# Float32 keys and values in a long fused kernel: cross-attention keys and values computed unsplit, the memory prepared early, two value groups moved into the attention

**Trace summary.** One profiled execution on the slowest core, in us unless ns is written; L12 is line 12 of the kernel. 1 busy time (PEld: TensorE's weight loads), 2 busy tenths in 40 slices (PEclk: granted clock), 3 DMA queues, 4 the chain that ended last, 5 costly groups with the idle time before them and its releaser, 6 DMA issues.

```text
span 2266.3 us, 34831 instructions
## 1 busy us (share of the span) xinstructions
PE 2187.9 (97%) x13959; PEld 1962.6 (87%) x13959; DVE 1744.1 (77%) x1924; ACT 1327.3 (59%) x1310; POOL 76.9 (3%) x160
## 2 busy tenths in 40 slices
PE   7999999999989999999999999999999999999997
PEld 5989988999989899989898888888888788888886
DVE  6769967874796456558864788888888888888887
ACT  3565435653535444444444777777777777777775
POOL 5002200000000000000000000000000000000000
PEclk9999999999999999999999999999999999999999
DMA  9647857656544366555253599999999999999995
GB/s 289 186 126 227 269 180 209 182 181 180 155 133 149 94 168 186 175 172 181 97 194 105 214 367 359 366 330 364 359 367 357 337 368 359 367 342 361 361 370 184
DMA packets 414875, 564.90 MB, mean 249 GB/s; under 512 B 17114, under 2 KB 268228, under 8 KB 414720
## 3 DMA queue, kind: packets, MB, share of 16 engines
q1 hardware_dynamic: 409680, 555.26, 72.5%
q0 software_dynamic: 5040, 7.41, 1.3%
HBM read 560.79 MB, written 1.84 MB: 248 GB/s over the span
## 4 chain that ended last, share of the span: by engine, by line
PE 76%; DVE 14%; ACT 3%; issue 2%; DVEq 0%; ACTq 0%
PE pair L1146 57%; PE misc L1146 13%; DVE wlo L1759 4%; DVE arena L2128 3%; DVE opf L1826 2%; PE misc L1668 1%; DVE wlo L2102 1%; ACT whi L653 1%; PE pair L1636 1%; PE misc L1210 0%; DVE opl L1777 0%; PE misc L1231 0%; PE misc L1645 0%; PE misc L1646 0%; PE misc L1320 0%
## 5 line engine op out<-in xcount | busy, mean ns | idle before, releaser
L2102 DVE TENSOR_TENSOR wlo<-raw,whi 128x2048 fp32r<-128x2048 f32 x336 | 764.2, 2289 | 117.3 <-ACT whi L1028 116.0
L1028 ACT CAST whi<-raw 128x2048 fp32r<-128x2048 f32 x336 | 643.0, 1916 | 203.0 <-PE pair L1146 121.5
L1759 DVE TENSOR_TENSOR wlo<-raw,whi 128x2048 fp32r<-128x2048 f32 (+1 forms) x174 | 384.9, 2215 | 175.7 <-ACT whi L653 174.9
L1146 PE MATMUL pair<-hh,whi 128*128 128x256 f32 x1408 | 406.1, 288 | 12.4 <-DVE hl L1777 7.9
L1146 PE MATMUL pair<-hl,whi 128*128 128x256 f32 x1408 | 401.7, 285 | 0.0
L1146 PE MATMUL pair<-hh,wlo 128*128 128x256 f32 x1408 | 401.5, 285 | 0.0
L1146 PE MATMUL pair<-whi,oph 128*128 128x512 f32 (+1 forms) x1024 | 391.8, 383 | 4.5 <-DVE wlo L2102 4.5
L1146 PE MATMUL pair<-whi,opl 128*128 128x512 f32 (+1 forms) x1024 | 386.4, 377 | 0.0
L1146 PE MATMUL pair<-wlo,oph 128*128 128x512 f32 (+1 forms) x1024 | 386.3, 377 | 0.0
L653 ACT CAST whi<-raw 128x2048 fp32r<-128x2048 f32 (+1 forms) x174 | 320.5, 1842 | 87.7 <-PE pair L1146 68.7
L1146 PE MATMUL pair<-oph,whi 128*128 128x256 f32 x1104 | 317.3, 287 | 5.2 <-issue 3.0
(11 more groups left out here) (465 smaller groups left out, 2618.6 us busy)
## 6 DMA issues: line engine op xcount, KB each, us to landing
raw<-in_moe_w_gate_dram SPq DMA_DIRECT2D x112, 1024.0 KB, 7.0
raw<-in_moe_w_up_dram SPq DMA_DIRECT2D x112, 1024.0 KB, 7.4
raw<-in_moe_w_down_dram SPq DMA_DIRECT2D x112, 1024.0 KB, 7.0
raw<-in_w_in_dram SPq DMA_DIRECT2D x38, 1024.0 KB, 5.7
raw<-in_w_mod_dram SPq DMA_DIRECT2D x24, 1024.0 KB, 5.7
raw<-in_w_up_dram SPq DMA_DIRECT2D x44, 512.0 KB, 5.3
raw<-in_w_xkv_dram SPq DMA_DIRECT2D x16, 1024.0 KB, 5.6
raw<-in_ffn_w_gate_dram SPq DMA_DIRECT2D x22, 512.0 KB, 4.0
```

The lines of the kernel that those rows point to most:

```text
L1028: act.copy(whi[:, q, :], raw[:, r, :]).then_inc(sem("hi_ready"), 1)
L1146: ins = pe.matmul(out_, lhs, rhs, start=start and i == 0, stop=stop and i == 2)
L1759: dve.tensor_tensor(wlo[:, i_ % SPLIT, 0:size], raw[:, raw_of(n), 0:size], whi[:, i_ % SPLIT, 0:size].bitcast(F32), ALU.subtract).then_inc ...
L2102: dve.tensor_tensor(wlo[:, q, :], raw[:, r, :], whi[:, q, :].bitcast(F32), ALU.subtract).then_inc(sem("lo_ready"), 1)
```

**Timings so far.**

| | us |
|---|---|
| median of 3 runs | 2267.78 (2266.68 to 2268.14) |
| the profiled execution's own time | 2268.0 |
| its span in the profile | 2266.3 |
| PE busy (share of the span) | 2187.9 (97%) |
| DVE busy | 1744.1 (77%) |
| ACT busy | 1327.3 (59%) |
| one cast to the high part in these layers (ScalarE, line 653, mean) | 1.842 |
| one subtraction to the low part (VectorE, line 1759, mean) | 2.215 |

**Reference program.**

```python
def hybrid_mixer(xn, ...):
    z = xn @ w_in
    ya = silu(layernorm(causal_depthwise_conv(a_val * sigmoid(a_gate), conv_a_w) + conv_a_b))   # 31 taps
    yb = b_gate * causal_depthwise_conv(c_gate * b_in, conv_b_w)                                # 3 taps
    yc = chunk_spatial_gate(gelu(c_u), layernorm(gelu(c_v)), gmlp_ws, gmlp_b)
    return rmsnorm_in_groups_of_64(concatenate([ya, yb, yc])) @ w_mix_out

def memory_cross_attention(xn, memn, w_xq, w_xkv, w_xo):
    q = (xn @ w_xq).reshape(bsz, s, X_HEADS, X_HEAD_DIM)          # 4 heads of 256
    k, v = jnp.split(memn @ w_xkv, 2, axis=-1)
    p = jax.nn.softmax(einsum(q, k) * X_HEAD_DIM ** -0.5)
    return einsum(p, v).reshape(bsz, s, D_MODEL) @ w_xo

for layer in range(2):
    h = h + hybrid_mixer(rmsnorm(h), ...)
    h = h + memory_cross_attention(rmsnorm(h), rmsnorm(mem, norm_mem_g[layer]), ...)
    h = h + (swiglu(rmsnorm(h)) if layer == 0 else moe_swiglu(rmsnorm(h)))
```

**Change tried.**

- The eight key and value groups of each layer are no longer split. `whole_group` multiplies the raw float32 buffer by the float32 memory: 16 matmuls for a group in place of 48. Their raw buffers are given back when TensorE has used them (`raw_used`).
- The memory is loaded once, into a spare raw buffer, normalised once, and transposed and scaled ahead of each layer: inside the loops of "up" and "up2". The first key group runs beside the norm before the mixer.
- In the mixer `keys(1..3)`, `values(0)` and `values(1)` remain, the value groups in token halves; `values(2)` and `values(3)` run among the heads of the attention. The `keep_busy` fillers of these places (5, 8 and 5 matmuls in the mixer; 5, 2 and 2 in the attention) are taken out.
- VectorE's order in the mixer changes: larger portions of taps, the centring of the first branch before the rest of the short convolution.
- Splitting ahead now counts groups of both kinds (`last_split`).

```diff
+WHOLE = ("xk0", "xk1", "xv0", "xv1")
 (plan)
+        dense(f"xk{l}", w["w_xkv_2"][l], [(0, 256)], "dve")
         for t in range(3):
             dense(f"mixa{l}", ...)
 ...
-        for j in range(4):
+        for j in range(1, 4):
             dense(f"xk{l}", w["w_xkv_2"][l], [(j * 256, 256)], "dve")
-        for j in range(4):
+        for j in range(2):
             dense(f"xv{l}", w["w_xkv_2"][l], [(D + j * 256, 256)], "dve")
         for j in range(4):
             dense(f"mixout{l}", w["w_mix_out_2"][l], [(j * 256, 256)], "dve")
         for j in range(4):
             dense(f"xq{l}", w["w_xq_2"][l], [(j * 256, 256)], "dve")
+        for j in range(2, 4):
+            dense(f"xv{l}", w["w_xkv_2"][l], [(D + j * 256, 256)], "dve")
         for j in range(4):
             dense(f"xo{l}", w["w_xo_2"][l], [(j * 256, 256)], "dve")
 (sync)
+                        if freed_by[n] in whole_no:
+                            sp.wait_ge(sem("raw_used"), whole_no[freed_by[n]] + 1)
 (scalar and vector)
+    def last_split(n, more):
+        return splits_in[min(line_no[n] + more, len(splits_in) - 1)] - 1
             def ahead_of(g, n=2):
-                ahead(split_no[first_slot[g]] + n)
+                ahead(last_split(first_slot[g], n))
 (tensor)
+            def whole_group(g, x, weights_move=False, amid=None, halves=(0, 1)):
+                q, n = pair_of[g], first_slot[g]
+                if halves[0] == 0:
+                    free_pair(g)
+                    pe.wait_ge(sem(f"landed{raw_of(n)}"), landed_at[n])
+                for m in halves:
+                    for c in range(DC):
+                        if amid is not None and (m, c) == (0, 4):
+                            amid()
+                        cols = raw[:, raw_of(n), c * 256:(c + 1) * 256]
+                        half = slice(m * P, (m + 1) * P)
+                        lhs, rhs = (x[:, c, half], cols) if weights_move else (cols[:, half], x[:, c])
+                        ins = pe.matmul(pair[:, q, m, 0:T], lhs, rhs, start=c == 0, stop=c == DC - 1)
+                if halves[-1] == 1:
+                    ins.then_inc(sem("raw_used"), 1)
 ...
+                x_scores(0)
+                x_scores(1)
+                values(2)
+                x_turned(0)
+                x_scores(2)
+                x_values(0)
+                x_turned(1)
+                x_scores(3)
+                x_values(1)
+                values(3)
+                x_turned(2)
+                x_turned(3)
+                x_values(2)
+                x_values(3)
 (vector, attention; ScalarE follows the same order. The ahead_of is unchanged text)
                 ahead_of(stage_groups[f"xo{l}"][0])
 ...
+                x_max(0)
+                x_max(1)
+                x_share(0)
+                x_share(1)
+                memory_low("xv", 2)
+                x_probs_low(0)
+                x_max(2)
+                x_probs_low(1)
+                x_out_low(0)
+                x_max(3)
+                x_share(2)
+                x_out_low(1)
+                x_share(3)
+                memory_low("xv", 3)
+                x_probs_low(2)
+                x_probs_low(3)
+                x_out_low(2)
                 x_out_low(3)
```

More of the change, by code:

```diff
@@ L226, in build_program @@
                 plain_no[n] = len(plain_no)
+            elif stage in WHOLE:
+                whole_no[n] = len(whole_no)
             else:
@@ L229, in build_program @@
                 slot_of.append(n)
+            if reader is not None:
+                line_no[n] = len(line_no)
+                splits_in.append(len(split_no))
             if plain_no.get(n) in SPARE_MODS:
@@ L241, in build_program, with used @@
     n_split = len(split_no)
+    def last_split(n, more):
+        return splits_in[min(line_no[n] + more, len(splits_in) - 1)] - 1
+    def used(n):
+        return ("raw_used", whole_no[n] + 1) if n in whole_no else ("slot_used", split_no[n] + 1)
     bands = nc.dram_tensor("bias_bands", (NHEAD, BAND_ROWS, BAND), F32).ap()
@@ L375, in build_program @@
         gb = aview(5216, 3, P)
-        sq3 = cg
-        m_tok = work[:, :, :].rearrange("p a b -> p (a b)").rearrange("p (i d) -> p i d", i=TB)
-        m_sq = oph[:, 0:8, :].rearrange("p a b -> p (a b)").rearrange("p (i d) -> p i d", i=TB)
+        sq3, sq3a = cg, aview(2048, 3, T)
+        m_tok = raw[:, RING, :].rearrange("p (i d) -> p i d", i=TB)
+        m_sq = raw[:, RING + 1, :].rearrange("p (i d) -> p i d", i=TB)
+        memory = raw[:, RING + 1, :].rearrange("p (c t) -> p c t", c=DC)
         xin, keys_at = [b[:, 0:8, :] for b in (oph, opl)], [b[:, 8:16, :] for b in (oph, opl)]
@@ L601, in _ @@
                         .then_inc(sem(f"bias_landed{h % 2}"), 16)
+            pool.wait_ge(sem("mod_direct"), pe_no[23] + 1)
+            pool.wait_ge(sem("mod_summed"), dve_no[21] + 1)
+            pool.dma_start(m_tok, w["mem_2"][0].rearrange("(i p) d -> p i d", p=P)).then_inc(sem("mem_landed"), 16)
             for l in range(2):
@@ L655, in ahead_of @@
             def ahead_of(g, n=2):
-                ahead(split_no[first_slot[g]] + n)
+                ahead(last_split(first_slot[g], n))
             def group(g):
                 last = first_slot[g] + len(groups[g][1]) - 1
-                ahead(split_no[last] + 2)
-                act.wait_ge(sem("slot_used"), split_no[last] + 1)
-                return pair[:, pair_seq[g] % PAIRS, :, 0:T]
+                ahead(last_split(last, 2))
+                name, count_ = used(last)
+                act.wait_ge(sem(name), count_)
+                return pair[:, pair_of[g], :, 0:T]
             def norm(name, src, after, shift=None):
@@ L670, in norm @@
                     g = stage_groups[after][j]
-                    ahead(split_no[first_slot[g]] + len(groups[g][1]) + 1)
+                    ahead(last_split(first_slot[g], len(groups[g][1]) + 1))
                     act.wait_ge(sem("dve_read"), reads_at[g])
@@ L868, in _, with memory_gained @@
             row_copy(pe_no[23])
+            def memory_gained(l, j):
+                mg = VROW["norm_mem_g_2"] + DC * l
+                act.wait_ge(sem("mem_turned"), 4 * l + j + 1)
+                for c in (2 * j, 2 * j + 1):
+                    act.activation(memory[:, c], misc[:, c // 2, (c % 2) * T:(c % 2 + 1) * T], ACT.Copy,
+                                   scale=vec[:, mg + c:mg + c + 1]).then_inc(sem("mem_ready"), 1)
             ups = stage_groups["up"]
@@ L886, in _, with keys, values @@
                     act.copy(oph[:, j - 2], uf[:, (j - 2) % 3]).then_inc(sem("u_hi"), 1)
+                if j == MEM_SQUARES:
+                    act.wait_ge(sem("mem_landed"), 16)
+                    for i in range(TB):
+                        act.activation(m_sq[:, i], m_tok[:, i], ACT.Square, accum_out=tiny[:, 0, i:i + 1]).then_inc(sem("mem_sq"), 1)
+                    act.wait_ge(sem("mem_sq"), 2)
+                    act.activation(tiny[:, 1, 0:2], tiny[:, 0, 0:2], ACT.Sqrt, bias=consts[:, 0:1], scale=1.0 / D)\
+                        .then_inc(sem("mem_rt"), 1)
+                if MEM_READY <= j < MEM_READY + 4:
+                    memory_gained(0, j - MEM_READY)
             for l in range(2):
                 norm(f"mix{l}", xT, ("down", "down2")[l])
+                def keys(j):
+                    ps = group(stage_groups[f"xk{l}"][j])
+                    act.copy(keys_at[0][:, 2 * j:2 * j + 2, :], ps).then_inc(sem("kvq_hi"), 1)
+                def values(j):
+                    ps = group(stage_groups[f"xv{l}"][j])
+                    act.copy(values_at[0][:, :, j * 256:(j + 1) * 256], ps).then_inc(sem("kvq_hi"), 1)
+                keys(0)
                 for t, g in enumerate(stage_groups[f"mixa{l}"]):
@@ L894, in _ @@
                     act.activation(sgm[:, t % 2], ps[:, 1], ACT.Sigmoid).then_inc(sem("ya_sig"), 1)
[L896 to L901, removed]
                 ps = group(stage_groups[f"mix_bg{l}"][0])
@@ L908, in _ @@
                 act.copy(cg[:, 0:2, :], ps).then_inc(sem("act_read"), 1)
[L910 to L914, removed]
                 ahead_of(stage_groups[f"mix_bin{l}"][0])
@@ L922, in _ @@
                 act.activation(vb[:, 0:2], ps, ACT.Gelu_apprx_tanh).then_inc(sem("act_read"), 1)
[L924 to L930, removed]
                 act.wait_ge(sem("centred"), 6 * l + 3)
                 act.activation(sq3, vb, ACT.Square).then_inc(sem("mix_sq"), 1)
-                keys(0)
+                keys(1)
                 act.wait_ge(sem("squares_summed"), SUMS.index(f"v{l}") + 1)
                 act.activation(rt[:], misc[:, 1, 0:T], ACT.Sqrt, bias=consts[:, 0:1], scale=1.0 / 320).then_inc(sem("root_ready"), 1)
-                keys(1)
+                keys(2)
                 for i in range(TB):
@@ L993, in x_out, with x_probs @@
                     act.copy(hh[:, 2 * h:2 * h + 2, :], x_bank(l, h).rearrange("p (a b) -> p a b", a=2)).then_inc(sem("xo_hi"), 1)
[L995 to L999, removed]
```

(159 more changed lines are left out.)

55 lines of the change are left out of this document (24 added, 31 removed).

**Outcome.** Change in run time: +1.1%.

| | before | after |
|---|---|---|
| median of 3 runs (us) | 2267.78 (2266.68 to 2268.14) | 2294.18 (2290.61 to 2294.39) |
| profiled execution's own time | 2268.0 | 2290.61 |
| its span | 2266.3 | 2288.9 |
| PE busy | 2187.9 | 2190.2 |
| DVE busy | 1744.1 | 1701.9 |

The kernel became slower by 1.1%: ratio 1.0111, 95% interval 1.0095 to 1.0127, +26.4 us at the medians. That is small, but the interval lies clear of 1. VectorE lost 42 us of work and ScalarE 31 us, and TensorE gained 2.

A forecast was written before the change was run, and what follows sets the result against it. TensorE was 97% busy, but VectorE was taken to set the mixer's end. Per layer -16 (mixer) - 1.5 (norm) + 2 (transposes) + 22 (attention) = +6.5, +13 for two, shaded to +10: 2278 us, range 2254 to 2298.

The forecast's parts named there:

- The key and value groups cost TensorE 1.2 us more each: Key and value groups on TensorE: sixteen float32 products should take 6.9 us, against 5.74 for a split group of 48.
- The first maximum comes 21 us after the queries: Cross-attention: third output group's load waits for values(2), so the first maximum begins some 21 us after the queries, before about 5.
- The attention grows by 22 us a layer: Cross-attention: it receives 13.8 us of value groups and TensorE idles before the first maximum; some 22 us longer a layer.
- The mixer loses 16 us a layer: Mixer: splits, memory work and part of the short convolution leave VectorE's path before the centring; 16 us less a layer.
- VectorE's centring comes 22 us earlier: Mixer: VectorE's last centring, which ended at 1118.0 us, was put some 22 us earlier.
- the tail behind it gives back 6: Mixer after the centring: VectorE's moved work precedes the square, less TensorE work hides the last norm; about 6 us lost.
- Beside the norm ahead of the mixer the key group is hidden and keeps the clock up: Norm before the mixer: the key group beside it is hidden and keeps the clock up, about 1.5 us less a layer.
- the transposes of the memory add 2: Among the "up" groups: the transposes add 2 us a layer.
- The sum, +13, shaded to +10: Whole kernel: -16 - 1.5 + 2 + 22 = +6.5 us a layer, +13 for two, shaded to +10.
- The strongest way to the other side, 2240 us: Mixer falls to TensorE's own work, 25 us less a layer; late load costs half; end near 2240 us; faster 0.27.

**Why the prediction was half right: the direction and the cause, not the size.**

The main cause of the outcome is one late load. Before the first maximum of each cross-attention's softmax, ScalarE and VectorE split three groups of the output matrix ahead. The ring has four raw buffers, and the change puts values(2), the third value group, exactly four places ahead of the third of these groups, so its load can't start until TensorE has finished values(2). In the old kernel a query group stood there, whose buffer was free early. TensorE then waited 12.3 us in each layer, and its granted clock was 0.56 behind the wait. With only two groups split ahead, and all else as changed, the kernel took 2264.19 us, 0.2% less than the old kernel, where the whole change took 2294.18 us, 1.1% more. With only that load held back in the old kernel, it took 2288.45 us, 0.86% more than the old kernel.

The forecast was 2278 us, +10, in a range of 2254 to 2298. The measured 2294.18 us lies inside the range, but the change was +26.4 us, 2.6 times the forecast.

**The key and value groups cost TensorE 1.2 us more each.** Right: sixteen float32 products took 6.91 us, as forecast, against 5.74.

**The first maximum comes 21 us after the queries, behind the scores, values(2), the load, its cast and its subtraction.** Right: 20.9 us, through these links.

**The attention grows by 22 us a layer.** Right: 22.7 to 44.9 us in both. Of the 22.2 us, 14.2 are the late load and its slow clock, since the attention took 30.7 us with two groups split ahead; the other 8.0 stayed with the two value groups and the new order of the heads.

**The mixer loses 16 us a layer: VectorE's centring comes 22 us earlier, and the tail behind it gives back 6.** Right in sum, 16.6 and 15.7 us, and partly by luck, as both parts were smaller. The centring came 19.7 us earlier in the second layer, since TensorE's key groups followed each other on the chain from 1084.73 to 1108.34. The tail gave back 3.2 and 4.0 us. In it TensorE waited 4.6 us for the square that VectorE's moved work held up, and 4.2 us for the last norm's reciprocal, with no value group to fill it. The 16 products behind each of these waits ran at granted clocks of 0.69 and 0.50 and took 5.4 and 5.7 us in the second layer, where they had taken 3.5 and 2.9 at full clock. With values(2) and values(3) back in the mixer the second of these waits was gone, and the products behind it took 3.0 us.

**Beside the norm ahead of the mixer the key group is hidden and keeps the clock up (-1.5 us), and the transposes of the memory add 2: +0.5 a layer.** The first step that failed. The stage that ends with the mixer's first product grew by 2.8 us in the second layer and by 4.5 in the first. The key group is 6.91 us of work beside waits of 5.2 us (1.3 and 3.9), and the norm's stretch grew from 7.2 to 8.3 us; the transposes took 1.75 us, as forecast. The clock did stay up, and that gave back about 2.8 us of the mixer's first products (an estimate: 20.2 us before, 17.4 at the pace of the new kernel). But behind the mixer's first group TensorE waited 2.1 us for VectorE to read the key group out, a wait that the forecast put at nothing. This is read from the trace; no run took that wait out. Together that is some +2 us in the second layer in place of +0.5. In the first layer another 1.7 us stand in the stage; kernels with the same text up to there differ by 2.9 us, so they are not put down to the change.

**The sum, +13, shaded to +10.** The second step that failed. By stages the trace comes to +22.7 (11.4 in the first layer, 10.4 in the second, 0.9 in the rest), and no row stood behind the shading of 3 us. The terms missed 9.7 us: 6.3 in the two stages with the norms (7.3 where 1.0 was forecast), 2.4 in the output matrix and queries, which the sum put at nothing, 0.9 in the rest and 0.4 in the attentions, less 0.3 in the mixers. In the second layer's output matrix the 240 products behind the 4.2 us wait took 31.6 us at a granted clock of 0.91; at the pace of 120.6 ns, measured at full clock, they would take 28.9, an estimate. The medians differ by another 3.8 us: the profiled pair was 22.6 us apart, 2290.61 being the fastest of its three runs. That part lies in no stage of the trace.

**The strongest way to the other side, 2240 us.** Not seen. It asked for 25 us less in each mixer and half of the late load's price; the mixers lost 16.6 and 15.7 and the attention grew by the full 22. Even with the two value groups back in the mixer the kernel took 2254.5 us.

**What to carry to other kernels.**

When a group begins to hold its ring buffer for longer, count as many places on as the ring has buffers, and ask what waits for the group that lands there, and whether that wait stands ahead of a chain that doesn't need it. An engine that prepares work ahead in program order blocks on the last thing of its look-ahead, so the depth has to be checked at each place where the order of the loads changes. And work put into idle time has to be followed to the point where its result is read out: here a 6.9 us key group was put beside 5.2 us of waits, which lengthened the stretch by 1.1 us only, but TensorE then waited 2.1 us until VectorE had read the group.

**What the runs showed of the hardware.**

A stretch of 12 us without products cost more than its length: the twelve products of a score took 2.56 us behind it at a granted clock of 0.56, against 1.45 us at full clock, and the same 2.56 us stood behind the 10.3 us wait of the old kernel with its load held back. Shorter waits did it too: behind one of 4.2 us sixteen small products took 5.65 us at a granted clock of 0.50, against 2.89 us at full clock. An unsplit float32 product took 432 ns, 3.6 times a part of a split one, so three parts were cheaper on TensorE than one float32 product (5.74 against 6.91 us a group); what the unsplit form saves is on VectorE and ScalarE, 2.2 and 1.8 us a group.
